# Query, key and forget-gate matmuls of a recurrent front: two PSUM banks or five in turns

**Profiler page.** How to read it: one execution, slowest core, us unless ns; L and a number is a source line. 1 busy time by engine, 2 the same in 40 slices (tenths; PEclk the granted TensorE clock), 3 DMA queues, 4 the chain that set the end, 5 groups by cost and what they waited for, 6 DMA issues and landing times.

```text
span 3894.4 us, 58186 instructions; the slowest of 8 cores (3876.5 to 3894.4 us)
## 1 busy us (share of the span) xinstructions
PE 3493.5 (90%) x19864; PEld 1803.2 (46%) x19864; DVE 1930.5 (50%) x3306; ACT 1811.1 (47%) x2969; POOL 216.3 (6%) x274
## 2 busy tenths in 40 slices
PE   6778989999877889999977888999997788899997
PEld 3335445554434444555433444455543354455554
DVE  4842474443783356444477236544467524744435
ACT  4857741122585873111367685221137768412223
POOL 1001000000001000000000100000000000000000
PEclk8998999999999999999998999999999889999998
DMA  8031033333313013333321301333340121333322
GB/s 210 12 39 33 26 66 44 39 39 55 88 22 41 24 44 60 39 39 39 79 58 23 41 26 57 50 39 39 39 120 7 23 40 39 66 39 39 39 28 87
DMA packets 215208, 187.99 MB, mean 48 GB/s; under 512 B 15548, under 2 KB 205500, under 8 KB 210828
## 3 DMA queue, kind: packets, MB, share of 16 engines
q0 software_dynamic: 200640, 97.07, 20.4%
q1 hardware_dynamic: 11404, 53.37, 4.1%
q10 hardware_dynamic: 2880, 33.82, 2.4%
HBM read 238.11 MB, written 43.20 MB: 72 GB/s over the span
## 4 chain that ended last, share of the span: by engine, by line
PE 77%; ACT 9%; DVE 6%; issue 6%; DMA 1%; ACTq 0%; another core or an unknown queue 0%; DVEq 0%; SPq 0%
PE ps L889 23%; PE ps L925 22%; PE ps L820 6%; PE ps L846 5%; PE ps L698 5%; PE ps L871 4%; PE ps L796 3%; ACT ARENA L1156 3%; PE ps L752 2%; PE ps L656 2%; DVE HID L1312 1%; ACT HQ L1041 1%; DVE ARENA L1266 1%; PE ps L822 1%; DVE ZT L1224 1%
## 5 line engine op out<-in xcount | busy, mean ns | idle before, releaser
L1134 ACT ACTIVATE ARENA<-ps 128x512 f32<-128x512 f32 (+2 forms) x640 | 318.8, 515 | 1302.2 <-PE ps L889 1295.4
L925 PE MATMUL ps<-HID,WBA 128*128 128x512 bf16 (+2 forms) x5120 | 908.0, 339 | 11.1 <-DVE HID L1368 7.7
L889 PE MATMUL ps<-ZT,WBA 128*128 128x512 bf16 (+2 forms) x5120 | 897.4, 338 | 0.0
L925 PEld LDWEIGHTS ps<-HID,WBA 128*128 128x128 bf16 x5120 | 467.5, 98 | 445.9 <-issue 20.3
L889 PEld LDWEIGHTS ps<-ZT,WBA 128*128 128x128 bf16 x5120 | 464.7, 98 | 429.1
L1156 ACT ACTIVATE ARENA<-ps 128x768 bf16<-128x768 f32 (+5 forms) x768 | 569.0, 780 | 164.4 <-PE ps L822 79.0
L1368 DVE TENSOR_TENSOR HID<-ARENA 128x512 bf16<-128x512 f32 (+2 forms) x640 | 366.2, 587 | 509.0 <-ACT ARENA L1134 509.0
L1416 DVE TENSOR_TENSOR HQ<-ps,HQ 128x512 f32<-128x512 f32 (+2 forms) x640 | 366.9, 586 | 503.9 <-PE ps L925 503.0
L820 PE MATMUL ps<-HQ 70*128 70x144 bf16 (+5 forms) x1792 | 406.0, 314 | 85.7 <-ACT ARENA L1156 74.7
L846 PE MATMUL ps<-ARENA,HID 128*128 128x144 bf16 (+5 forms) x1792 | 403.0, 316 | 30.9 <-ACT HID L1179 25.3
L752 PE MATMUL ps<-ZT,WBA 128*128 128x512 bf16 (+2 forms) x1280 | 274.1, 370 | 112.2 <-ACT HQ L1041 103.5
(11 more groups left out here) (109 smaller groups left out, 2795.3 us busy)
## 6 DMA issues: line engine op xcount, KB each, us to landing
WBA<-w_up POOLq DMA_DIRECT2D x64, 512.0 KB, 5.9
WBA<-w_dn POOLq DMA_DIRECT2D x64, 512.0 KB, 5.9
hsp<-HQ SPq DMA_DIRECT2D x12, 2048.0 KB, 7.2
HQ<-hsp ACTq DMA_DIRECT2D x12, 2048.0 KB, 7.8
WBA<-w_in POOLq DMA_DIRECT2D x40, 512.0 KB, 6.9
ARENA<-hin SPq DMA_DIRECT2D x16, 512.0 KB, 8.7
WBA<-w_out POOLq DMA_DIRECT2D x16, 512.0 KB, 9.0
hout<-MR SPq DMA_DIRECT2D x15, 512.0 KB, 2.6
```

The lines of the kernel that those rows point to most:

```text
L889: x = mm_(PS[k % 4][:, 0:n], lhsT=w[:, kc, mm * 128:mm * 128 + 128], rhs=ZT[:, kc, t0:t0 + n], start=(kc == 0), stop=(kc == 7))
L925: x = mm_(PS[4 + k % 4][:, 0:n], lhsT=w[:, kc, mm * 128:mm * 128 + 128], rhs=HID[:, kc, t0:t0 + n], start=(kc == 0), stop=(kc == 7))
L1134: act_(out=RL[k % 4][:, 0:n], in_=PS[k % 4][:, 0:n], func=AF.Relu).then_inc(*KUA.up((l, g, u, mm, ti)))
```

**Starting point.**

- median of three runs: 3895.53 us
- profiled execution, its own time: 3895.5 us
- its span, slowest core: 3894.4 us (cores 3876.5 to 3894.4)
- busy: TensorE, VectorE, ScalarE: 3493.5, 1930.5, 1811.1 us
- layer 1's front, 1038 to 1185 us: TensorE, VectorE, ScalarE busy: 110.3, 111.5, 116.9 of 147 us
- idle of TensorE before L752 until L1041, all layers: 103.5 us in 57 waits

**Task.**

```python
def block(h, l):                       # h: (8, 2064, 1024), 16 meta tokens ahead of 2048
    z = rmsnorm(h, attn_norm_g[l])
    proj = z @ w_in[l]                 # q, k, v: 512 each; forget logits: 8; xr, yr: 512 each
    q, k, v, f_logit, xr, yr = jnp.split(proj, splits, axis=-1)
    log_f = jax.nn.log_sigmoid(f_logit + b_f[l])
    attn = forgetting_attention(qh, kh, vh, log_f)       # 8 heads of 64, causal
    xc = causal_depthwise_conv(xr, conv_w[l], conv_b[l])
    # rg_lru
    r = sigmoid(block_diag_linear(xc, w_ga, b_ga))
    i = sigmoid(block_diag_linear(xc, w_gx, b_gx))
    log_a = RG_C * r * log_sigmoid(lru_L)
    a = exp(log_a)
    u = sqrt(-expm1(2 * log_a)) * i * xc
    hr = associative_scan(a * h + u)   # along the 2064 positions
    rec = hr * gelu(yr)
    mix = concat([rmsnorm(attn, attn_out_g[l]), rmsnorm(rec, rec_out_g[l])])
    h = h + mix @ w_out[l]
    z = rmsnorm(h, mlp_norm_g[l])
    return h + relu(z @ w_up[l])**2 @ w_down[l]
```

**Patch.** Fillers ahead of the first gates keep banks 6 and 7. Behind the gates of each tile the fillers take banks 6, 7, 1, 2, 3 in turns, beginning with 6 for every tile. A filler waits for the eviction of the item that last had its bank, and in banks 1 to 3 for the gate activation that reads the bank too. The next tile's gates wait for the evictions of the fillers in their banks. The order of the work on all engines stays.

```diff
--- before.py
+++ after.py
@@ -76,6 +76,19 @@
 
 FILL = front_fill()
 FILLS = [it for part in FILL for it in part]
+
+FBANK = [(6, 7)[i % 2] for i in range(len(FILL[0]))] + [(6, 7, 1, 2, 3)[i % 5] for part in FILL[1:] for i in range(len(part))]
+FPREV = [max([i for i in range(k) if FBANK[i] == FBANK[k]], default=None) for k in range(len(FILLS))]
+
+
+def fill_tile(k):
+
+    return [n - 1 for n, part in enumerate(FILL) for _ in part][k]
+
+
+def fill_last(n, banks):
+
+    return [max(ks) for ks in ([k for k in range(len(FILLS)) if FBANK[k] == b and fill_tile(k) == n] for b in banks) if ks]
 
 
 def front_pe():
@@ -704,6 +717,9 @@
                 b = 2 * (c % 2)
                 e.wait_ge(*GL[par][l])
                 e.wait_ge(*KRD[l, "cb", n, c])
+                if n > 0 and c < 2:
+                    for k in fill_last(n - 1, ((1,), (2, 3))[c]):
+                        evicted(k)
                 if c >= 2:
                     e.wait_ge(*KRA[l, "i", n, c - 2])
                 elif n > 0:
@@ -726,13 +742,21 @@
                     x = mm_(PS[0][:, 0:N], lhsT=ones_bf, rhs=RSQ[:, c, 0:N], start=(c == 0), stop=(c == 3))
                 x.then_inc(*KRP.up((l, "sq", n)))
 
+            def evicted(k):
+                if FILLS[k][0] == "f":
+                    e.wait_ge(*KFA[(l,) + FILLS[k][1:]])
+                else:
+                    e.wait_ge(*KQB[(l,) + FILLS[k][1:]])
+
             def fill(it):
                 k = FILLS.index(it)
-                ps = PS[6 + k % 2]
-                if k >= 2 and FILLS[k - 2][0] == "f":
-                    e.wait_ge(*KFA[(l,) + FILLS[k - 2][1:]])
-                elif k >= 2:
-                    e.wait_ge(*KQB[(l,) + FILLS[k - 2][1:]])
+                ps = PS[FBANK[k]]
+                if FPREV[k] is not None:
+                    evicted(FPREV[k])
+                if FBANK[k] < 4:
+                    e.wait_ge(*KRA[l, "i", fill_tile(k), 2 if FBANK[k] == 1 else 3])
+                elif FPREV[k] is not None:
+                    pass
                 elif l == 0:
                     e.wait_ge(*LA_[15])
                     e.wait_ge(*LD_[15])
@@ -787,7 +811,8 @@
                 if i < 2:
                     e.wait_ge(*KRA[l, "gelu", 4, 3])
                 elif i < 4:
-                    e.wait_ge(*KQB[(l,) + qk[-1]])
+                    for k in fill_last(4, (6, 7)):
+                        evicted(k)
                 elif i % 2 == 0:
                     e.wait_ge(*KVA[l, i - 4])
                 else:
@@ -1020,7 +1045,7 @@
 
             def evict(it):
                 t0, n = TT[it[-1]]
-                ps = PS[6 + FILLS.index(it) % 2]
+                ps = PS[FBANK[FILLS.index(it)]]
                 if it[0] == "f":
                     e.wait_ge(*KFP[l, it[1]])
                     e.wait_ge(*KRD[l, "sm2", -1])
```

**After the run.** About level: a run takes 0.25% less time than it did.

The changed kernel took 3887.67 us (median of 13 runs, 3882.33 to 4409.86) against 3895.53 us. The ratio of the comparable runs is 0.9975, 95% interval 0.9965 to 0.9986: 0.25% of 3895.53 us, about 9.7 us faster, and a difference beyond the noise. The profiled execution took 3884.29 us.

What follows compares the result with a forecast made beforehand. It took ScalarE's kept order to bound the recurrent front, with about 104 us of TensorE's waits as ceiling. Tile 0's 3.4 us times four layers, 13.6 us, off 3895.5 gave about 3882 us, range 3864 to 3898.

Steps and rivals of the forecast that it cites:

- That the fillers of tiles 1 to 3 would only exchange several waits for one: Recurrent front: with ScalarE's order kept, several short TensorE waits become one of about 8 us before the norm's sum.
- That tile 0 would save 3.4 us: Tile 0's last filler ends at about 1062, not 1069.3; the next gates start 3.4 us sooner a layer.
- That tile 4 would give nothing: Late front: ScalarE waits for VectorE's outputs (4.40 us at 1184.35), so the banks' saving is not on the path.
- The way to the other side: Tiles 1 and 2 lose 2 us each to TensorE's lower clock, 16 us over four layers: about 3898 us.

**Why the forecast sum was close, from two terms of which one was too large and one was missing.**

Gelu 0 to gelu 4 are the five gelu steps of a layer on ScalarE: gelu n stands in the gates of tile n+1, gelu 4 behind tile 4. The front runs from the first gate of tile 0 to the first value matmul; its times are means over cores and layers.

The main cause first. Three banks more took nearly all of TensorE's waits for the evictions of fillers away (103.5 us in the whole kernel, 2.7 left), but ScalarE's and VectorE's order was kept, and TensorE waited for ScalarE elsewhere: before the norm's sum it waits 112.3 us instead of 22.2, and averaged over the cores its idle time fell by only 5.0 us. The front became 3.64 us a layer shorter, 14.6 us over four layers in the profiled fronts, in two places. Up to gelu 1 it is 1.24 us, which comes from tile 0. In the last step, from gelu 3 to gelu 4, it is 2.29 us, and it comes from TensorE's clock. The measured time fell by a quarter of a per cent, about 9.7 us.

The forecast of 3882 us was 3.4 us a layer from tile 0 alone, 13.6 us in all. That the fronts gave nearly this sum is luck: tile 0 gave a third of its term, and the rest came from a step that the forecast had put at nothing.

**That the fillers of tiles 1 to 3 would only exchange several waits for one: right, but the row that binds is another.** The forecast laid it to ScalarE's unbroken row of work, which does set the start of the sum. Behind the sum, though, ScalarE itself waits for VectorE, 1.33 us before the next gelu. With the other three fillers put ahead of the sum too, the wait before it in tile 1 fell from 9.69 to 1.72 us, and the next gelus started where they had, to 0.2 us a step. In the changed kernel gelu 1 follows VectorE directly. Its timeline in layer 1, from the last product of the gates to the write of the normed output:

```profile
1073.63 0.69 DVE L1322 SCALAR_TENSOR_TENSOR HID<-HID,ARENA 128x512 f32<-128x512 f32 x1 [0.46 <-ACT HID L1109]
...
1101.03 2.74 DVE L1307 SCALAR_TENSOR_TENSOR MR<-HID,PP,ARENA 128x512 bf16<-128x512 f32 x4
```

And the gelu's first row in ScalarE's timeline:

```profile
1103.85 1.28 ACT L1090 ACT_TABLE_LOAD   x1 [1.33 <-DVE MR L1307]
```

From 1073.63 VectorE has no wait of more than its own 0.17 us up to the write at 1101.03, whose end at 1103.77 lets gelu 1 start. TensorE was ready 0.1 us before, at 1103.66, with the end of the projection that the gelu reads, the last eight matmuls here:

```profile
1096.57 7.09 PE L711 MATMUL ps<-ZT,WBA 128*128 128x384 bf16 x40
```

With 12.8 us a layer of VectorE's forget-gate work moved out of tiles 0 to 3, the step from gelu 0 to 1 was 38.76 us instead of 38.82; with the fillers ahead of the sum, 38.63; with both, 36.95, and the kernel was at 0.9921 of the kernel before (0.9902 to 0.9941).

**That tile 0 would save 3.4 us: the schedule was right, the clock was left out.** The forecast put the last filler at about 1062 and the end of the evictions at 1068.6, counted from tile 0's gates at 1043.97; after the change they came at 1051.1 and 1057.4, with the gates at 1032.71, so to 0.4 us as forecast. But the third projection behind them now waits 3.66 us, and 24 matmuls then take 7.03 us at a granted 0.76. With matmuls of no use in the waits they take 5.34 at 1.00. The start of gelu 1, counted from the first gate, is 73.01 us before, 71.77 after the change, and 69.63 with these matmuls: 1.24 us gained, 3.38 without the loss of clock (0.19 of it in tile 1). The gain is tile 0's: with five banks there alone gelu 1 starts at 71.54, with five in tiles 1 to 4 alone at 73.13. That 3.38 is close to the forecast term. The step that failed is the pace of the projections behind a new wait, which the forecast took as unchanged: 1.7 us in the trace, 1.95 up to gelu 0 and 2.14 up to gelu 1.

**That tile 4 would give nothing: wrong, and it is the larger part.** The wait for VectorE's output, 4.40 us on ScalarE at 1184.35, was rightly read as the end of the step before (gelu 2 to 3 is 32.33 us before, 32.31 after). What was missed is TensorE behind that wait. Before, it had done two `yr` projections and waited for gelu 3 to free a bank; the next two, in TensorE's timeline before (L698 is a projection, after the change L711):

```profile
1186.28 2.72 PE L698 MATMUL ps<-ZT,WBA 128*128 128x384 bf16 x8 [4.57 <-ACT HID L1065]
1189.03 2.77 PE L698 MATMUL ps<-ZT,WBA 128*128 128x384 bf16 x8
```

The busy table before, for the stretch of these two (granted clock behind the POOL column):

```profile
1186.20:1191.80 5.60, 5.52 (x20) 2.86 (x21) 2.57 (x6) 2.44 (x8) 0.00 (x0) 0.50 0.16 37
```

The same two after the change, in TensorE's timeline and in the busy table:

```profile
1172.18 1.46 PE L711 MATMUL ps<-ZT,WBA 128*128 128x384 bf16 x8 [1.93 <-ACT HID L1090]
...
1173.61 1.46 PE L711 MATMUL ps<-ZT,WBA 128*128 128x384 bf16 x8
```

```profile
1172.00:1175.10 3.10, 2.92 (x22) 1.91 (x23) 2.48 (x6) 2.54 (x9) 0.00 (x0) 1.00 0.09 22
```

The three fillers behind the sum of tile 3 (L752, after the change L776), before and after:

```profile
1173.87 4.99 PE L752 MATMUL ps<-ZT,WBA 128*128 128x512 bf16 x24
```

```profile
1160.57 6.63 PE L776 MATMUL ps<-ZT,WBA 128*128 128x512 bf16 x24
```

After the change the sum (1.87 us instead of 1.02) and these fillers (6.63 instead of 4.99) are slow and bring TensorE to this wait later. It waits 1.93 us instead of 4.57, stays at the higher clock, and each of the two projections, which do lie on the path to gelu 4, takes 1.46 us instead of 2.72 and 2.77: 2.6 us in this layer, where the step is 2.29 us shorter in the mean. Three runs bear it out. With matmuls of no use ahead of the sum its fillers took 4.92 us, TensorE came earlier and waited 4.45 us, the next projection took 2.08 us, and the step from gelu 3 to 4 went back up from 20.97 to 22.86 us. With five banks in tile 0 only, the wait was 4.58 us and the step 23.43; with five in tiles 1 to 4 only, 1.73 us and again 20.97. With all fillers ahead of the sum the step also went up, to 22.94 us, but by another way: there a gate's wait of 4.45 us for a filler's copy had brought the clock down before TensorE came to the wait for the gelu.

**The way to the other side, 2 us lost in tiles 1 and 2 to the lower clock: not so.** The clock does fall there (the sum of tile 1 takes 1.86 us instead of 1.02), but with it held by matmuls of no use in the waits the steps from gelu 0 to 1 and 1 to 2 are only 0.19 and 0.28 us shorter. The first is held by VectorE, as above. The loss sat in tile 0.

**From 14.6 us in the fronts to 9.7 in the time: open.** In the profiled executions attention is 2.16 us a layer longer, 8.6 in all, though nothing in it changed. For the mean core this nearly closes the sum: the fronts give 12.5 us when the two fronts of layer 3 are taken in that ran at a granted 0.81 (last section), attention takes 8.6 and the values 1.5, the MLP gives 2.4, which leaves 4.8 us, and the mean core's span fell by 5.4. The slowest core gained more, 9.7 us over all runs. Single attentions lie between 230.8 and 240.1 us before and between 232.7 and 241.8 after. Of the 16 of the changed kernel that took 235.5 us or more, 13 ran their first 35 us at a granted 0.61 to 0.76; the other 16 ran them at 0.91 or more. Two cores of the same execution of the changed kernel in layer 0, in a stretch near the start, the first with 240.0 us and the second with 233.1:

```profile
295.00:330.00 35.00, 31.05 (x254) 24.15 (x255) 5.83 (x20) 26.98 (x51) 1.04 (x2) 0.71 0.13 20
```

```profile
295.00:330.00 35.00, 28.59 (x299) 19.63 (x300) 6.73 (x22) 29.57 (x56) 4.51 (x8) 1.00 0.40 45
```

Both kinds occur in both kernels. The long kind (235.5 us or more) is 6 of 32 before and 16 of 32 after. The front's new, shorter last step does not sort them: with it there are 8 (VectorE's forget-gate work moved) and 9 (five banks in tiles 1 to 4 only), and without it 2 (all fillers ahead of the sum), 7 (five banks in tile 0 only) and 15 (matmuls of no use in the waits); it is 5 with the fillers and the forget-gate work both moved. What brings the long kind about stays open; each count is from one execution.

**What to carry to other kernels.**

More buffers for one consumer take a wait away only where the engine that empties them has time left; where its order is fixed, look for the next thing that it releases, and ask what lies on the path behind that. Price every wait that is made longer or shorter by what TensorE does behind it as well: here one new wait of 3.66 us cost about 2 us a layer in clock, and one cut from 4.57 to 1.93 us gave 2.3. Where two engines bind within a microsecond, take work from both at once, or neither edit shows.

**What the runs showed of the hardware that was not expected.**

A slower burst made a later one faster. Matmuls at the lower clock in tile 3 shortened the next wait, so that the clock did not fall there; keeping the clock up ahead brought the fall back (2.08 us behind 4.45 us of wait, against 1.46 behind 1.93).

In layer 3 two cores of the changed kernel's profiled execution, 0 and 1, ran most of the front at a granted clock of 0.81, between the two levels, and their fronts took 171.2 and 172.0 us where the other six took 162.7 to 164.8. The busy table of a stretch of it, for core 1 and then for core 2:

```profile
2985.80:2993.80 8.00, 8.00 (x34) 3.59 (x33) 2.87 (x6) 4.79 (x8) 0.00 (x0) 0.81 0.00 0
```

```profile
2985.00:2993.00 8.00, 7.95 (x46) 4.40 (x46) 7.62 (x8) 4.60 (x9) 0.00 (x0) 1.00 0.00 1
```

The Trainium skill's page "TensorE: Matmul & The Clock Gate" names, in its section "Seeing it yourself", a third state of 13/16 that takes the whole die once three of its cores run dense matmuls. The 0.81 agrees with that ratio; that the whole die goes there does not show here, since cores 2 and 3 of the same die took 162.9 us each and core 2 had a granted 1.00 in the stretch above.
